# A delta-rule scan's walk: from one order of phases with fronts ahead to three interleaved threads of steps

## The chip, the cores and the metric

One Trainium2 chip, one core. The metric is the device time of the whole kernel in microseconds (us), the median of several runs. The kernel is one program of some 120,000 instructions that runs two blocks of a model one stage after another; only one stage, the function `rwkv_scan`, is changed. All data are 32-bit floats.

## What is computed

The stage computes the RWKV branch's delta rule over 2048 + 256 tokens, for 6 heads of 64 and 2 directions. Cut to its core:

```python
def step(S, inp):                       # one token
    w_t, k_t, v_t, kk_t, a_t = inp[:5]
    sa = jnp.einsum('bhvk,bhk->bhv', S, kk_t)
    S = (S * w_t[:, :, None, :] - sa[..., None] * (kk_t * a_t)[:, :, None, :]
         + v_t[..., None] * k_t[:, :, None, :])
    y = jnp.einsum('bhvk,bhk->bhv', S, inp[5]) if emit else None
    return S, y
```

The context (256 tokens) is scanned first and gives only a state; the 2048 latent tokens give outputs. Direction 1 runs over the tokens backwards.

## The kernel before

Tokens are taken in chunks of 128, so there are NS = 18 steps, 2 of context and 16 of latent tokens. In each step there are NU = 6 units `u`, one for each pair of heads `g` (NG = 3) and direction `d`. Within a chunk of 128 the rule is solved in two halves of 64 tokens, for two heads side by side, so that nearly all matmuls are 64x64 tiles of the array: four places, by head (input partitions) and half (output partitions) or the other way round.

A step of `rwkv_scan` (L1433) has three parts.

- **Fronts**, per unit: GpSimd scales the loaded tile (`scaled`, L1557), TensorE turns four 128x128 tiles into `gram` (`turned`, L1606 to L1615, `nc.tensor.transpose`, L1614), ScalarE copies them out (L1724), TensorE makes 12 or 16 small products of the unit in `gram` again (`grams`, L1617), VectorE masks and copies those out (L1755), and GpSimd makes the start of the inverse `W` from them (`start_of`, L1571). `gram` is one pair of PSUM banks: `turned` of a unit waits until VectorE has read the unit before (`m4_done`, L1612).
- **Doubling rounds**, per pair `g`, 5 levels: phase "z" (8 matmuls, 16 in the first level), a copy by ScalarE (L1731), phase "n" (12 matmuls, 8 in the last level), and on VectorE two predicated copies and a transpose (L1767, L1768, L1770; one copy, L1765, in the last level). Each `g` has its own pair of banks, `db[g]`.
- **Outputs**, per pair `g`: phase "x" (8 matmuls, ScalarE L1734), phase "p" (8 matmuls, VectorE L1776, then 32 matmuls into `gram`, ScalarE L1737), phases "f" and "s", one for each half of the chunk: 4 matmuls for the state and 4 for the output, then VectorE L1786 and L1789.

What sets the order: `walk` (L1484) goes through `PHASES` (L1446), for each phase through the three pairs, and each engine's program is written out by it in this same order. `AHEAD` (L1447) puts the fronts of the next step into the rounds: units 0 to 4 at "z" of levels 1 to 5, unit 5 at "n" of level 5; `turned` stands behind the phase of pair 0, `grams` behind that of pair 2. So the rounds of a step are interleaved with fronts of the next one, and the outputs of the step follow with nothing beside them but the other two pairs. In "p" of pair 0 TensorE waits for all fronts (L1683), since `gram` is used again there. SyncE loads `X` (two buffers) when VectorE has finished "p" of a pair (L1538), and stores `Y` per pair (L1545). Nothing is looped: all 18 steps are written out, so every matmul is an instruction of its own. All matmuls but the transposes go through one helper, so they have one line, L1604.

Of the kernel before, what the change touches and what calls it, by code (L numbers as in the profile page):

```python
# [14 lines left out]
P = 128  # L15
# [1417 lines left out]
def rwkv_scan(nc, R, E, masks, levels, eye, ident, YR):  # L1433
# [6 lines left out]
    LV = 6  # L1440
    X_I, X_AL, X_RH, X_BE, X_KA, X_V = range(6)
    K_AL, K_BE, K_KA, K_V, K_A, K_AR, K_KL, K_KR, K_AT, K_S0, K_Z, K_W0 = 0, 1, 2, 3, 4, 5, 6, 7, 8, 9, 10, 11
# [6 lines left out]
    PRODS, EVACS = 15, 18  # L1449

    with ExitStack() as ctx:
        s = Scope(nc, ctx, "rsc")
        X = [[s.sb(f"X{b}{u}", [P, 6, P]) for u in range(NU)] for b in range(2)]
# [5 lines left out]
        GY = [s.sb(f"GY{g}", [P, 2, 2, 2, HD]) for g in range(NG)]  # L1459
        Y = [s.sb(f"Y{g}", [P, 2, 2, HD]) for g in range(NG)]  # L1460
        S = [[s.sb(f"S{a}{g}", [P, 2, HD]) for g in range(NG)] for a in range(2)]
# [8 lines left out]
        x_in = [s.sems(f"x_in{b}", NU) for b in range(2)]  # L1470
        xe_ready, tl_full, tl_done, gram_full, m4_done, s0_ready, start_ready = (
            s.sem(n) for n in ("xe_ready", "tl_full", "tl_done", "gram_full", "m4_done", "s0_ready", "start_ready"))
        prod, evac, gy_done, y_out = (s.sems(n, NG) for n in ("prod", "evac", "gy_done", "y_out"))

        def scan(step):

            for n in range(NS):
                step(n // 2, n % 2, n >= NCX)

        def after(k, b):  # L1480

            return None if k == NLT // 2 and b == 1 else ((k, 1) if b == 0 else (k + 1, 0))

        def walk(k, b, emit, phase, turned, grams):  # L1484

            nxt = after(k, b)
            for i, (w, lev) in enumerate(PHASES):
                for g in range(NG):
                    phase(k, b, emit, w, lev, g)
                    if nxt and i in AHEAD and g == 0:  # L1490
                        turned(*nxt, AHEAD[i])
                if nxt and i in AHEAD:
                    grams(*nxt, AHEAD[i])

# [17 lines left out]
        with nc.Block() as block:  # L1512
            @block.sync
            def _(sp):
                def load(b, u, src):
                    x = X[b][u]
                    if u % 2 == 0:
                        sp.dma_start(x[:, X_AL:, :], src).then_inc(x_in[b][u], 16)
                        return
                    sp.dma_start(x[:, X_RH:, :], src[:, 1:, :]).then_inc(x_in[b][u], 16)  # L1520
# [3 lines left out]
                for dst, src in ((mk, masks), (lv, levels), (ey, eye), (idn, ident), (e, E)):  # L1524
                    sp.dma_start(dst[:], src).then_inc(const_in, 16)
                for b in range(2):
                    for u in range(NU):
                        m, d = divmod(u, 2)
                        c = NLT + b if d == 0 else NS - 1 - b
                        load(b, u, R[c, m, d])  # L1530

                def step(k, b, emit):
                    if k < NLT // 2:
                        for u in range(NU):
                            m, d = divmod(u, 2)
                            c = k * 2 + b if d == 0 else k * -2 + (NLT - 1 - b)
                            if d == 0:
                                sp.wait_ge(evac[m], k * (2 * EVACS) + (b * EVACS + 16))  # L1538
                            load(b, u, R[c, m, d])
                    if emit:  # L1540
                        for g in range(NG):
                            sp.wait_ge(evac[g], k * (2 * EVACS) + (b + 1) * EVACS)
                            for d in range(2):
                                tok = k * (2 * P) + (b - 2) * P if d == 0 else k * (-2 * P) + (NS - 1 - b) * P
                                sp.dma_start(YR[d, g * P:(g + 1) * P, tok:tok + P], Y[g][:, d, :, :].rearrange("p c t -> p (c t)")).then_inc(y_out[g], 16)  # L1545

                scan(step)
                for g in range(NG):
                    sp.wait_ge(y_out[g], 32 * (NLT + 1))

            @block.gpsimd
            def _(pool):
                for g in range(NG):
                    nc.gpsimd.memset(S[0][g][:], 0.0).then_inc(zeroed, 1)
                pool.wait_ge(const_in, 16 * 5)

                def scaled(k, b, u):  # L1557

                    f = k * (2 * NU) + (b * NU + u)
                    x = X[b][u]  # L1560
                    pool.wait_ge(x_in[b][u], (k + 1) * (16 if u % 2 == 0 else 48))
                    if f >= 2:
                        pool.wait_ge(tl_full, f - 1)
                    ends = e[:, u, k * 4 + 2 * b:k * 4 + 2 * b + 2]
# [6 lines left out]
                def start_of(k, b, u):  # L1571

                    g, d, f = u // 2, u % 2, k * (2 * NU) + (b * NU + u)
                    pool.wait_ge(m4_done, f + 1)
                    tk = TK[b][g]
                    if d == 0:
                        nc.gpsimd.tensor_tensor(tk[:, K_S0, d, :], tk[:, K_A, d, :], lv[:, 0, d, 0, :], ALU.mult).then_inc(s0_ready, 1)
                        pool.wait_ge(s0_ready, k * NU + b * NG + g + 1)
                    nc.gpsimd.tensor_tensor(W[b][g][:, d, :, :], tk[:, K_S0:K_AT - 1:-1, d, :], ey[:].unsqueeze(1).broadcast_to([P, 2, P]),
                                            ALU.add).then_inc(start_ready, 1)  # L1580

                def fronts(k, b):
                    scaled(k, b, 0)
                    scaled(k, b, 1)
                    for u in range(NU):
                        start_of(k, b, u)
                        if u + 2 < NU:
                            scaled(k, b, u + 2)

                def step(k, b, emit):  # L1590
                    nxt = after(k, b)
                    if nxt:
                        fronts(*nxt)

                fronts(0, 0)
                scan(step)

            @block.tensor
            def _(pe):
                pe.wait_ge(const_in, 16 * 5)  # L1600
                pe.wait_ge(zeroed, NG)

# [3 lines left out]
                def turned(k, b, u):  # L1606

                    f = k * (2 * NU) + (b * NU + u)
                    x = X[b][u]
# [21 lines left out]
                def phase(k, b, emit, w, lev, g):  # L1631
# [4 lines left out]
                    if w == "z":  # L1636
                        if lev == 1:
                            if g == 0:
                                pe.wait_ge(tl_done, k * (2 * NU) + (b + 1) * NU)
# [2123 lines left out]
```

## Time and profile before

| | |
|---|---|
| median of 3 runs | 5591.31 us (5584.62 to 5598.19) |
| span of the profiled execution | 5597.2 us |
| TensorE busy, whole kernel | 4914.9 us (88%) |
| the scan, first GpSimd work to last output | some 1036 to 1731 us of the span |
| TensorE granted clock, whole kernel | 0.943 |

The page gives no other time of the profiled execution than its span; of the three runs the highest, 5598.19 us, is 1.0 us over it. The page's first two parts give busy time for each engine and the span in 40 slices of 140 us; the scan covers slices 8 to 13 (1.0 is 10 tenths; a digit is a busy share in tenths). PE are TensorE's matmuls and PEld its weight loads, which overlap them; DVE is VectorE, ACT ScalarE, POOL GpSimd.
### The profile page before, as it was taken

What the parts mean: (1) busy time and instruction counts of PE and PEld (TensorE: products, weight loads), DVE (VectorE), ACT (ScalarE), POOL (GpSimd) and SP (SyncE); (2) the same over time, 40 slices, a digit from 0 to 9 for tenths busy, and PEclk for the clock granted to TensorE, in tenths of its full rate; (3) what the DMA queues carried; (4) which work ended last, traced back from release to release, by engine and by line L of the source; (5) the groups of instructions that cost most, each with busy time, mean ns of one, the idle gap of its engine ahead of it and who ended that gap; (6) DMA issues with size and microseconds to landing.
All of it is one profiled execution on the core that took longest, in us unless ns stands there. A gap on an engine that the chain in (4) does not pass through costs nothing. (4 is left out here: it accounts for less than half of the span.)

```text
span 5597.2 us, 120188 instructions
## 1 busy us (share of the span) xinstructions
PE 4914.9 (88%) x51393; PEld 3760.1 (67%) x51393; DVE 3410.5 (61%) x5671; ACT 1867.4 (33%) x3105; POOL 1317.3 (24%) x1186
## 2 busy tenths in 40 slices
PE   4899999788887885879999669999897999979989
PEld 1688888677776783668887434444486888766667
DVE  4346656455556875776991668888755000258877
ACT  2234444333334541332111334444404000126642
POOL 2211111232330000341000037777535111000012
PEclk6999999899998997989999879999998999979999
DMA  6434434222121104743322420000264121220135
GB/s 224 125 128 146 157 138 155 100 69 69 58 72 70 44 25 165 227 146 98 111 96 104 163 60 18 18 18 16 92 196 131 70 73 71 105 95 33 41 127 159
DMA packets 446653, 561.50 MB, mean 100 GB/s; under 512 B 82782, under 2 KB 337770, under 8 KB 434106
## 3 DMA queue, kind: packets, MB, share of 16 engines
q1 hardware_dynamic: 376060, 365.75, 21.2%
q10 hardware_dynamic: 54766, 130.88, 6.2%
q0 software_dynamic: 15312, 57.45, 2.6%
q8 instruction: 391, 6.41, 0.5%
q14 instruction: 124, 1.02, 0.1%
HBM read 350.86 MB, written 203.12 MB: 99 GB/s over the span
## 5 line engine op out<-in xcount | busy, mean ns | idle before, releaser
L164 PE MATMUL p_bank<-p_hT_high,p_w_high 128*128 128x512 f32 (+1 forms) x2744 | 1038.2, 378 | 7.8 <-PEq L37 7.8
L165 PE MATMUL p_bank<-p_hT_low,p_w_high 128*128 128x512 f32 (+1 forms) x2744 | 1030.3, 375 | 0.0
L166 PE MATMUL p_bank<-p_hT_high,p_w_low 128*128 128x512 f32 (+1 forms) x2744 | 1030.2, 375 | 0.0
L164 PEld LDWEIGHTS p_bank<-p_hT_high,p_w_high 128*128 128x128 f32 x2744 | 517.8, 189 | 109.8 <-issue 17.5
L166 PEld LDWEIGHTS p_bank<-p_hT_high,p_w_low 128*128 128x128 f32 x2744 | 517.6, 189 | 93.9
L165 PEld LDWEIGHTS p_bank<-p_hT_low,p_w_high 128*128 128x128 f32 x2744 | 517.9, 189 | 91.8
L3007 POOL TENSOR_TENSOR at_acc<-at_acc,at_p 128x512 f32<-128x512 f32 x256 | 414.5, 1619 | 124.9 <-ACT at_p L2943 102.1
L2943 ACT ACTIVATE at_p<-at_sc 128x1024 f32<-128x1024 f32 (+1 forms) x296 | 284.7, 1013 | 379.5 <-PE at_sc L2834 368.1
L3049 DVE TENSOR_REDUCE at_mx<-at_mb 128x2 f32<-128x1024 f32 (+1 forms) x280 | 342.1, 1222 | 51.1 <-PE at_mb L2845 50.8
L164 PE MATMUL o_bank<-o_w_high,o_m_high 128*128 128x512 f32 x800 | 314.5, 393 | 63.5 <-POOL o_m_low L158 63.5
L1046 DVE COPY p_o<-p_bank 128x512 f32<-128x512 f32 (+1 forms) x52 | 33.8, 651 | 466.7 <-PE p_bank L166 466.7
L165 PE MATMUL o_bank<-o_w_low,o_m_high 128*128 128x512 f32 x800 | 313.3, 392 | 0.0
L166 PE MATMUL o_bank<-o_w_high,o_m_low 128*128 128x512 f32 x800 | 313.1, 391 | 0.0
L1604 PE MATMUL rsc_db<-rsc_W,rsc_TK 64*64 64x64 f32 x8640 | 276.4, 225 | 37.3 <-issue 21.4
L2866 PE MATMUL at_ob<-at_p,at_V 128*64 128x512 f32 (+1 forms) x1184 | 283.3, 599 | 0.7 <-ACT at_osb L2950 0.7
L1604 PEld LDWEIGHTS rsc_db<-rsc_W,rsc_TK 64*64 64x64 f32 x8640 | 230.2, 135 | 77.0 <-issue 46.4
L2833 PE MATMUL at_sc<-at_Q,at_K 128*128 128x512 f32 (+1 forms) x592 | 247.5, 419 | 2.2 <-DMA at_Q<-attention_tops 2.2
L413 ACT COPY p_o<-p_bank 128x512 f32<-128x512 f32 (+1 forms) x147 | 82.2, 560 | 476.5 <-PE p_bank L166 466.0
L3081 DVE TENSOR_TENSOR at_acc<-at_acc,at_p 128x512 f32<-128x512 f32 x256 | 205.5, 803 | 55.8 <-ACT at_p L2943 49.4
L2834 PE MATMUL at_sc<-at_Q,at_K 128*128 128x512 f32 (+1 forms) x592 | 232.4, 394 | 0.0
L164 PEld LDWEIGHTS o_bank<-o_w_high,o_m_high 128*128 128x128 f32 x800 | 151.6, 189 | 97.3 <-POOL o_m_low L158 65.8
L1755 DVE TENSOR_TENSOR rsc_TK<-rsc_gram,rsc_mk 128x640 f32<-128x640 f32 x108 | 96.3, 892 | 197.2 <-PE rsc_gram L1604 197.2
(434 smaller groups left out, 10014.5 us busy)
## 6 DMA issues: line engine op xcount, KB each, us to landing
pT<-p_o ACTq DMA_DIRECT2D x128, 256.0 KB, 2.3
rwkv_chunks<-p_arr POOLq DMA_DIRECT2D x54, 512.0 KB, 5.4
o_z<-pT SPq DMA_DIRECT2D x50, 512.0 KB, 5.4
o_y<-y SPq DMA_DIRECT2D x50, 512.0 KB, 6.5
pT<-p_eo ACTq DMA_DIRECT2D x96, 256.0 KB, 2.0
rsc_X<-rwkv_chunks SPq DMA_DIRECT2D x54, 320.0 KB, 4.0
x<-o_o ACTq DMA_DIRECT2D x32, 512.0 KB, 2.8
o_x<-x SPq DMA_DIRECT2D x32, 512.0 KB, 4.7
```

Source lines behind the costliest of these rows:

```text
L164: nc.tensor.matmul(out, lhs[0], rhs[0], start=start, stop=False)
L165: nc.tensor.matmul(out, lhs[0], rhs[1], start=False, stop=False)
L166: return nc.tensor.matmul(out, lhs[1], rhs[0], start=False, stop=stop)
L1604: return nc.tensor.matmul(out, l, r, start=start, stop=stop)
L1755: nc.vector.tensor_tensor(dst, src, mk[:, u % 2, 0:items, :].unsqueeze(1).broadcast_to([P, 2, items, C]), ALU.mult).then_inc(m4_done, 1)
L2833: nc.tensor.matmul(sc[t % 2][:, h, 0:n], K1[kv][:, keys], Q1[b % NBUF][:, h, 0:n], start=True, stop=False)
L2834: m = nc.tensor.matmul(sc[t % 2][:, h, 0:n], K2[kv][:, keys], Q2[b % NBUF][:, h, 0:n], start=False, stop=True)
L2866: m = nc.tensor.matmul(ob[h * HD:(h + 1) * HD, 0:n], V[:, tiles[j], kv * HD:(kv + 1) * HD], pr[t % 4][:, h, 0:n], start=(j == 0), stop=(t ...
L2943: nc.scalar.activation(pr[t % 4][:, :, 0:n], sc[t % 2][:, :, 0:n], ACT.Exp, scale=SC).then_inc(exp_done, 1)
L3007: nc.gpsimd.tensor_tensor(acc[b % 2][:, 1, 0:n], acc[b % 2][:, 1, 0:n], pr[t % 4][:, 1, 0:n], ALU.add).then_inc(sum_b, 1)
L3049: r = nc.vector.reduce_max(mx[b % 2][:, :, t:t + nt, c], top_bank(m)[:, :, 0:nt * n].rearrange("p h (j k) -> p h j k", j=nt), AX)
L3081: nc.vector.tensor_tensor(acc[b % 2][:, 0, 0:n], acc[b % 2][:, 0, 0:n], pr[t % 4][:, 0, 0:n], ALU.add).then_inc(sum_a, 1)
```

## The change

The scan is ordered anew. Iteration `n` (0 to NS) has NI = 15 slots, one per level and pair. In each slot stand: `asked` (the former "z") of item i, `grown` (the former "n") of item i-1, then one part of the outputs of step n-1 (slots 0 to 8: `solved`, `moves`, `gains` of each pair, slots 9 and 10: the two halves of `state` for all pairs together), then from slot 3 on `turned` or `grams` of a unit of step n+1. The rounds alternate between two pairs of banks, `inv[0]` and `inv[1]`, whatever the pair; the outputs have `db`, the fronts `gram` (the fronts of step 0 use all four pairs of banks in turn). `turned` no longer uses four 128x128 transposes: it multiplies with the identity in 64x64 tiles, 16 matmuls for each unit. `X` has three buffers instead of two; `GY`, `Y` and `S` are one tile for all three pairs, so that a copy of a state or an output is one instruction on VectorE for all pairs; `Y` is stored with 2 DMAs per step instead of 6. SyncE loads the first two units ahead of the constants. Many waits become finer, with semaphores of their own. The matmuls of `asked`, `grown`, `solved`, `moves`, `gains`, `state` and `grams`, and the operations on VectorE, ScalarE and GpSimd behind them, are as many and as large as before, but for the merged ones named.

```diff
-    PHASES = [(w, b) for b in range(1, LV) for w in "zn"] + [("x", 0), ("p", 0), ("f", 0), ("s", 0)]
-    AHEAD = {0: 0, 2: 1, 4: 2, 6: 3, 8: 4, 9: 5}
+    NI = NG * (LV - 1)
+    FIRST_HALF, SECOND_HALF = 3 * NG, 3 * NG + 1
+    FRONTS_AT = 3
...
-        X = [[s.sb(f"X{b}{u}", [P, 6, P]) for u in range(NU)] for b in range(2)]
+        X = [[s.sb(f"X{b}{u}", [P, 6, P]) for u in range(NU)] for b in range(3)]
...
+        GY = s.sb("GY", [P, NG, 8, HD])
+        Y = [s.sb(f"Y{b}", [P, NG, 4, HD]) for b in range(2)]
+        S = [s.sb(f"S{a}", [P, NG, 2, HD]) for a in range(2)]
...
+        inv = [ctx.enter_context(nc.psum_tensor(f"rsc_inv{x}", [P, 2, NT], F32)) for x in range(2)]
+        db = ctx.enter_context(nc.psum_tensor("rsc_db", [P, 2, NT], F32))
         gram = ctx.enter_context(nc.psum_tensor("rsc_gram", [P, 2, NT], F32))
-        db = [ctx.enter_context(nc.psum_tensor(f"rsc_db{g}", [P, 2, NT], F32)) for g in range(NG)]
...
+        def front_banks(f):
+
+            return (inv[0], inv[1], db, gram, db, gram)[f] if f < NU else gram
...
+                def turned(n, u):
+
+                    f = n * NU + u
+                    x, to = X[n % 3][u], front_banks(f)
                     pe.wait_ge(xe_ready, f + 1)
-                    if f:
+                    if f >= NU:
                         pe.wait_ge(m4_done, f)
+                    elif f >= 4:
+                        pe.wait_ge(m4_done, f - 1)
                     for j, src in enumerate((x[:, X_AL, :], XE[u % 2][:, 0, :], XE[u % 2][:, 1, :], x[:, X_V, :])):
-                        t = nc.tensor.transpose(gram[:, 0, j * P:(j + 1) * P], src, idn[:])
+                        for cp, h in LANES:
+                            t = mm(to[CHUNKS[cp], h, j * C:(j + 1) * C], src[HEADS[h], CHUNKS[cp]], idn[HEADS[h], HEADS[h]])
                     t.then_inc(tl_full, 1)
...
+                def asked(i):
+
+                    n, lev, g = item(i)
+                    tk, wt, d = TK[n % 2][g], W[n % 2][g], inv[i % 2]
+                    if lev == 1:
+                        pe.wait_ge(start_ready, n * NU + 2 * g + 2)
+                        pe.wait_ge(tl_done, n * NU + 2 * g + 2)
+                    else:
+                        pe.wait_ge(w_ready, i - NG + 1)
+                    if i >= 2:
+                        if item(i - 2)[1] == LV - 1:
+                            pe.wait_ge(w_ready, i - 1)
+                        else:
+                            pe.wait_ge(n_taken, taken(i - 1))
...
+                def grown(i):
+
+                    n, lev, g = item(i)
+                    tk, wt, flat = TK[n % 2][g], W[n % 2][g], inv[i % 2][:].rearrange("p b t -> p (b t)")
+                    pe.wait_ge(z_taken, i + 1)
...
+                def solved(n, g):
+
+                    tk, wt = TK[n % 2][g], W[n % 2][g]
+                    pe.wait_ge(w_ready, n * NI + NI - NG + g + 1)
+                    if g:
+                        pe.wait_ge(gy_ready, n * NG + g)
+                    elif n:
+                        pe.wait_ge(st_ready, 2 * n)
+                        if emitted(n):
+                            pe.wait_ge(y_ready, 2 * emitted(n))
...
+                for n in range(NS + 1):
+                    for j in range(NI):
+                        i = n * NI + j
+                        if n < NS:
+                            asked(i)
+                        if 1 <= i <= NS * NI:
+                            grown(i - 1)
+                        if n:
+                            g, part = divmod(j, 3)
+                            if j < FIRST_HALF:
+                                (solved, moves, gains)[part](n - 1, g)
+                            elif j <= SECOND_HALF:
+                                state(n - 1, j - FIRST_HALF)
+                        if j >= FRONTS_AT and n + 1 < NS:
+                            u, part = divmod(j - FRONTS_AT, 2)
+                            (turned, grams)[part](n + 1, u)
...
+                def state(n, x):
+                    dve.wait_ge(st_full, 2 * n + x + 1)
+                    dve.wait_ge(gy_ready, n * NG + NG)
+                    sums, ys = (db[:, b, 0:NG * P].rearrange("p (g u k) -> p g u k", g=NG, u=2) for b in range(2))
+                    gs = GY[:, :, 0::6, :] if x == 0 else GY[:, :, 4:1:-2, :]
+                    nc.vector.tensor_tensor(S[1 - x][:], sums, gs, ALU.add).then_inc(st_ready, 1)
```

## Rows read from the trace of the kernel before

**Rows 1.** The page's busy times, and the 40 slices (TensorE).

```profile
PE 4914.9 (88%) x51393; PEld 3760.1 (67%) x51393; DVE 3410.5 (61%) x5671; ACT 1867.4 (33%) x3105; POOL 1317.3 (24%) x1186
...
PE   4899999788887885879999669999897999979989
```

**Rows 2.** Windows: columns are us; then each engine's busy us (xrecords); clock; DMA share.

```profile
1036.00:1731.00 695.00, 576.67 (x21504) 507.90 (x21504) 363.66 (x1074) 225.80 (x486) 205.01 (x378) 0.97 0.21 63
1036.00:1061.40 25.40, 14.91 (x191) 11.74 (x195) 4.39 (x5) 3.52 (x6) 10.45 (x20) 0.50 0.38 128
1170.00:1500.00 330.00, 279.58 (x10468) 245.98 (x10472) 178.69 (x530) 109.51 (x238) 99.99 (x184) 0.99 0.22 63
1100.00:1700.00 600.00, 506.42 (x19179) 446.80 (x19182) 323.66 (x957) 200.37 (x433) 180.61 (x332) 0.99 0.22 63
1716.80:1731.00 14.20, 9.77 (x394) 8.86 (x389) 5.56 (x17) 3.44 (x6) 0.00 (x0) 0.98 0.10 28
```

**Rows 3.** Instructions of L1789: durations, first and last start.

```profile
L1789 DVE TENSOR_TENSOR rsc_Y<-rsc_db,rsc_GY x48: 414/415/416, 1169.6 to 1728.3; 128x256 f32<-128x256 f32 x48
```

**Rows 4.** Longest waits, 1100 to 1700 us: us in total, times, longest.

```profile
PEld rsc_db L1604 <- issue: 69.3, 154, 2.7
...
PE rsc_db L1604 <- issue: 46.0, 53, 2.6
...
PE rsc_gram L1604 <- issue: 16.7, 19, 1.7
...
PE rsc_db L1604 <- DVE rsc_W L1770: 12.0, 34, 0.5
```

**Rows 5.** Timeline of TensorE around one stop: start, us, what [idle <-releaser].

```profile
1431.50 0.28 PE L1604 MATMUL rsc_gram<-rsc_TK 64*64 64x64 f32 x2
1433.17 0.28 PE L1604 MATMUL rsc_gram<-rsc_TK 64*64 64x64 f32 x3 [1.40 <-issue]
```

**Rows 6.** Windows as in rows 2, each from the end of one stop to the next.

```profile
1433.16:1437.66 4.50, 3.66 (x128) 3.52 (x127) 2.56 (x9) 0.59 (x1) 0.97 (x2) 1.00 0.81 234
1437.66:1441.50 3.84, 3.04 (x126) 2.66 (x127) 0.83 (x1) 2.23 (x4) 0.00 (x0) 1.00 0.34 97
1331.83:1335.67 3.84, 3.82 (x128) 3.12 (x127) 3.01 (x10) 1.48 (x4) 1.67 (x3) 1.00 0.02 4
1335.67:1339.52 3.85, 3.56 (x128) 3.04 (x128) 3.02 (x10) 1.01 (x4) 2.12 (x4) 1.00 0.02 4
...
1480.21:1484.05 3.84, 3.39 (x127) 2.88 (x128) 1.73 (x5) 1.51 (x4) 0.78 (x2) 1.00 0.02 4
1484.05:1487.62 3.57, 3.55 (x128) 3.05 (x127) 2.39 (x9) 1.61 (x4) 1.45 (x3) 1.00 0.02 5
```

**Rows 7.** Instruction queue of TensorE's DMA, 1100 to 1700 us: packets, MB, share.

```profile
q8 instruction: 150, 2.46, 1.7%
```

**Rows 8.** The same view, transposes of L1614 alone, over the scan.

```profile
1036.00:1731.00 695.00, 73.86 (x432) 47.46 (x432) 0.97 0.21 63
```

**Rows 9.** A dense stretch (products of phase p), same columns.

```profile
1427.29:1428.22 0.93, 0.93 (x72) 0.93 (x66) 0.67 (x2) 0.45 (x1) 0.18 (x1) 1.00 0.00 0
```

**Rows 10.** Groups of instructions, 1036 to 1731 us: xcount | busy us, mean ns | idle before.

```profile
L1579 POOL TENSOR_TENSOR rsc_W<-rsc_TK,rsc_ey 128x256 f32<-128x256 f32 x108 | 78.7, 728 | 143.7 <-DVE rsc_TK L1755 139.5
...
L1567 POOL TENSOR_TENSOR rsc_XE<-rsc_X,rsc_e 128x256 f32<-128x256 f32 x108 | 66.4, 615 | 0.0
...
L1565 POOL TENSOR_TENSOR rsc_X<-rsc_ey,rsc_e 128x128 f32<-128x128 f32 x108 | 43.3, 401 | 90.8 <-DMA rsc_X<-rwkv_chunks 90.7
...
L1776 DVE TENSOR_TENSOR rsc_PQ<-rsc_db,rsc_X 128x256 f32<-128x256 f32 x108 | 40.8, 420 | 56.8 <-PE rsc_db L1604 56.8
...
L1737 ACT COPY rsc_GY<-rsc_gram 128x512 f32<-128x512 f32 x54 | 31.6, 586 | 81.5 <-PE rsc_gram L1604 81.5
...
L1786 DVE TENSOR_TENSOR rsc_S<-rsc_db,rsc_GY 128x128 f32<-128x128 f32 x108 | 30.8, 289 | 59.4 <-PE rsc_db L1604 59.3
L1734 ACT ACTIVATE rsc_X<-rsc_db 128x512 f32<-128x512 f32 x54 | 28.6, 597 | 29.9 <-PE rsc_db L1604 29.8
```

More of the change, by code:

```diff
@@ L1522, in load @@
                         sp.dma_start(x[:, X_AL, other(t)], src[:, 0, t]).then_inc(x_in[b][u], 16)
[L1524 removed]
+                for u in range(2):
+                    load(0, u)
+                for dst, src in ((e, E), (ey, eye), (idn, ident), (mk, masks), (lv, levels)):
                     sp.dma_start(dst[:], src).then_inc(const_in, 16)
[L1526 to L1530 removed]
@@ L1532, in step @@
[L1532 to L1545, printed above, removed]
@@ L1547, in _ @@
-                scan(step)
-                for g in range(NG):
-                    sp.wait_ge(y_out[g], 32 * (NLT + 1))
+                for u in range(2, NU):
+                    load(0, u)
+                for n in range(1, 3):
+                    for u in range(NU):
+                        load(n, u)
+                for n in range(NS):
+                    if n + 3 < NS:
+                        for u in range(NU):
+                            if u % 2 == 0:
+                                sp.wait_ge(pq_ready, NG * n + u // 2 + 1)
+                            load(n + 3, u)
+                    if n >= NCX:
+                        sp.wait_ge(y_ready, 2 * emitted(n + 1))
+                        for d in range(2):
+                            tok = (n - NCX) * P if d == 0 else (NS - 1 - n) * P
+                            sp.dma_start(YR[d, :, tok:tok + P].rearrange("(g p) t -> p g t", p=P),
+                                         Y[n % 2][:, :, 2 * d:2 * d + 2, :].rearrange("p g c t -> p g (c t)")).then_inc(y_out[n % 2], 16)
@@ L1716, in _ @@
-                scan(lambda k, b, emit: walk(k, b, emit, phase, turned, grams))
+                                at = g * P + u * HD
+                                last = mm(db[q, 0, at:at + HD], PQ[g][q, u, cp, 0, :], S[x][q, g, u, :])
+                    last.then_inc(st_full, 1)
+                    if n < NCX:
+                        return
+                    if x:
+                        pe.wait_ge(y_ready, 2 * emitted(n) + 1)
+                    for g in range(NG):
+                        for u in range(2):
+                            cp = x if u == 0 else 1 - x
+                            for q in HEADS:
+                                at = g * P + u * HD
+                                last = mm(db[q, 1, at:at + HD], S[x][q, g, u, :], PQ[g][q, u, cp, 1, :])
@@ new lines, in gains @@
+                def gains(n, g):
+                    act.wait_ge(gy_full, n * NG + g + 1)
+                    nc.scalar.copy(GY[:, g, :, :].rearrange("p (c x) k -> p c (x k)", c=2), db[:, :, 0:2 * P]).then_inc(gy_ready, 1)
+                act.wait_ge(const_in, 16 * 5)
+                for u in range(NU):
+                    turned(0, u)
+                for n in range(NS + 1):
+                    for j in range(NI):
+                        if n < NS:
+                            asked(n * NI + j)
+                        if n and j < FIRST_HALF and j % 3 != 1:
+                            (solved, None, gains)[j % 3](n - 1, j // 3)
+                        if j >= FRONTS_AT and n + 1 < NS and (j - FRONTS_AT) % 2 == 0:
+                            turned(n + 1, (j - FRONTS_AT) // 2)
@@ new lines, in _ @@
+                dve.wait_ge(const_in, 16 * 5)
+                for u in range(NU):
+                    grams(0, u)
+                for n in range(NS + 1):
+                    for j in range(NI):
+                        i = n * NI + j
+                        if 1 <= i <= NS * NI:
+                            grown(i - 1)
+                        if n and j < FIRST_HALF and j % 3 == 1:
+                            moves(n - 1, j // 3)
+                        elif n and FIRST_HALF <= j <= SECOND_HALF:
+                            state(n - 1, j - FIRST_HALF)
+                        if j >= FRONTS_AT and n + 1 < NS and (j - FRONTS_AT) % 2:
+                            grams(n + 1, (j - FRONTS_AT) // 2)
```

351 lines of the change are left out of this document (154 added, 197 removed).

## The prediction

> **What bounds the kernel now.** I read the page first: TensorE is the busiest engine of the kernel, 88% of the span, and busy 9 tenths in each slice of the scan [rows 1]. Then the view by windows: the scan takes 695 us, from 1036 to 1731; TensorE is busy for 577 us of it, VectorE for 364, ScalarE for 226, GpSimd for 205 [rows 2], so the last three have room. The first output add starts at 1169.6 us and the last one at 1728.3 [rows 3]; there are three per step and 16 steps with outputs, so 15 steps lie between them, less some 1 us, an estimate, from the first pair of a step to its last: (558.7 - 1) / 15 = 37.2 us per step.
>
> Next the waits, in the steady 600 us from 1100 to 1700. What one looks for in a scan is TensorE waiting for VectorE's new `W`. That is 12 us. TensorE's matmuls wait 46.0 + 16.7 = 63 us for "issue", for nothing that the profile shows [rows 4]. The timeline shows one of these stops: it falls between two products of one and the same phase, with no semaphore between them, 1.40 us idle [rows 5]. So I took windows from the end of one stop to the end of the next. Each holds 253 to 256 records, matmuls and weight loads together (a few can be missing from a trace), whatever is computed in it, and no window is shorter than 3.57 us; 3.84 us comes again and again [rows 6]. TensorE's instruction queue brought 150 packets, 2.46 MB, in the 600 us [rows 7]: 16 KB each, one for 38361 / 150 = 256 of the records of rows 2. So TensorE gets its code in blocks of 256 instructions and stops at the end of a block when the next one is not there. 600 / 150 = 4.00 us per block is the rate at which the scan runs, and 37.2 / 4.00 = 9.3 blocks make a step (43008 records [rows 2] / 256 / 18 = 9.33). If 3.84 us is the least that a block takes in the long run, 35.8 of the 37.2 us of a step are the supply of code. The kernel is bound by how many instructions TensorE has, not by what they compute.
>
> The Trainium skill says otherwise: Runtime: NRT & Kernel Launch, Instruction fetch mechanics, has code streamed in blocks of 256 instructions and the crossing from one block to the next mostly hidden. The block size agrees with the trace, the hiding does not. By that rule the sum below would be that of the first rival.
>
> **The change, part by part.**
> - *Transposes.* Before, a unit has 4 transposes, one matmul record and one weight load each: 432 and 432 records in the scan [rows 8]. After, it has 16 products with the identity, each two of both kinds like all products of L1604: 64 records for 8, so 56 x 108 = 6048 more, 43008 + 6048 = 49056 in all, or 191.6 blocks for 168.0. This is the main term: 23.6 more blocks, 14%. What the products themselves take is less than before: the transposes keep TensorE busy for 73.9 us / 108 = 0.68 us a unit [rows 8], and 32 matmul records at the rate of a dense stretch, 0.93 us / 72 = 12.9 ns [rows 9], take 0.41 us. That is 29 us of TensorE's time saved, and it is worth nothing while the code is late.
> - *Three threads, own banks.* This takes away waits for VectorE and ScalarE. Those shown are 12 us for `W` [rows 4]; they lie in time in which a block would be on its way anyway. I count nothing; bounds 0 and -12 us.
> - *Merged adds, `Y` DMAs 6 to 2 per step, third `X` buffer.* VectorE has 364 of 695 us [rows 2]. The loads of `X` show as 91 us in which GpSimd waits [rows 10], but TensorE's wait for GpSimd is not among its long ones [rows 4], and the third buffer only gives them more time. One add for the states of all pairs, now 0.29 us for each pair [rows 10], is at most 3 x 0.29 long. I count nothing; the cover is the code supply, and without it these are still on engines half idle.
> - *More waits.* `asked` now waits on two or three semaphores, on TensorE's queue, ahead of `grown` and everything behind it. What a wait costs as an instruction no row shows. Below: 0. Above: one more instruction for each of some 20 waits per step, 360 in all, 1.4 blocks, 5.5 us. I take 0.
> - *Start.* Before, 25.4 us pass from the first GpSimd work to the first round, at half the clock [rows 2], with one `gram` for six units in turn. With four pairs of banks the next limit is GpSimd: 0.40 + 0.61 + 0.73 us and half of an operation that I put at 0.4 to 0.5, 2.0 us a unit [rows 10], 12 for six, and 4 for the first load and the last products: 16 us.
> - *End.* Before, the last outputs lie in the 14.2 us from 1716.8 on [rows 2], three pairs side by side in their own banks. After, iteration NS has no rounds beside it and the pairs go through one `db` in turn: ScalarE 0.60, VectorE 2 x 0.42, ScalarE 0.59 [rows 10], products of about 0.45, 0.45 and 0.93 (gains have 64 matmul records, x and p 16 wider ones), five hand-overs of 0.2: some 4.9 us a pair, 15 for three, 3 for the two states. An estimate: 18 us.
>
> **The sum.** Fronts of step 0 (6 units of some 120 records: 2.8 blocks) and the last outputs (768 records: 3 blocks) are in start and end; 191.6 - 5.8 = 185.8 blocks lie between. Price of a block: ends 3.57 us, the shortest row, and 4.50, the longest [rows 6]; the mean now is 4.00 [rows 7] with some waits in it. I take 3.9, between 3.84, the value that repeats, and 4.00. So 185.8 x 3.9 = 725 us, with start and end 759, for 695 now: +64 us. The profiled execution has a span of 5597.2 us, 5.9 over the median of 5591.3 and 1.0 under the highest of the three runs; 5597 + 64 = 5661 against it, 5655 us as a median. At 3.75 us a block it would be 5627, at 4.2 5711: the forecast's own range is 5625 to 5715.
>
> **Rivals.**
> - *The stops are an accident of this order (faster).* If a block can come sooner when threads keep the queue moving, TensorE's own work decides. Now it is busy 279.6 of 330 us, 31.5 us a step [rows 2]; less 0.27 x 6 for the transposes, 29.9. The body is 185.8 / 10.65 = 17.4 steps, 522 us; with start and end 556, 139 less: 5452 us. With a stop of 63 / 150 = 0.42 us left at each block, 10.65 x 0.42 = 4.5 us a step, it is 634: 5530 us. For it: waits for `W` fall away, and the unsaturated engines could use the room. Against it: windows with quite different work last the same 3.84 us [rows 6]. 18%. The Trainium skill speaks for this rival twice: the section quoted above, and TensorEngine Tiling (Array Packing), Key Properties, by which a change of the array's tiling drains it; all such changes go here, and the measured 0.68 against 0.41 us a unit agrees with that.
> - *A block takes 3.57 us (no change).* That is the shortest row between two stops. 185.8 x 3.57 = 663, with start and end 697, +2: 5593 us. Against it: 3.84 is seen four times in six rows. The point of no change is 661 / 185.8 = 3.56 us. 9%.
> - *One pair of banks for outputs holds up TensorE's queue (slower still).* `solved` of the next pair waits for ScalarE's copy of `gains`, two slots of nothing else are too short, and each of nine parts stops the queue for 0.5 us: 4.5 us x 18 = 81 us on top: 5735. For it: ScalarE's copies take 0.6 us behind products of 0.45. Against it: between two parts stand `asked`, `grown` and a front, some 1.2 us of work, and the waits would run while a block is on its way. 5%.
> - *The change doesn't do what it says.* The identity products are written out like all others, so the count of records is sure; nothing else here can fail to take effect.
>
> **How the numbers follow.** Forecast 68%, 5655 us. A measurement of this kernel tells some 0.2%, 11 us, from no change; that is 5580 to 5602. Faster: the first rival and a little of the second, 19%. Same: 8%. Slower: forecast, third rival, 73%. The range takes in the forecast and the cases of no change and of the third rival at its lower side, and the upper edge of the first rival: 5560 to 5730.
>
> **What would show it.** TensorE's records in the scan 49056; the instruction queue with some 192 packets in the scan, one per 3.8 to 4.0 us; windows from stop to stop of 256 records, again not under 3.57 us; "issue" by far the largest wait of TensorE, over 100 us, and waits for VectorE near none; 41 to 42 us per step; transposes' group gone. The prediction is wrong if blocks come in under 3.5 us through the scan, or if stops come at other counts than 256.

## The result, and the profile after

The changed kernel takes 5686.75 us in the median of 4 runs (5684.25 to 5689.91), the old one 5592.64 us with a fourth run added (5584.62 to 5598.19): 94 us more, ratio 1.0171 (95% interval 1.0157 to 1.0186). Slower was forecast, 5655 us with 5560 to 5730.

The page of the changed kernel, first its parts 1 and 2 (the second is cut to TensorE's busy tenths, in slices of 142 us):

```profile
span 5688.1 us, 126361 instructions
## 1 busy us (share of the span) xinstructions
PE 4920.2 (86%) x54417; PEld 3788.8 (67%) x54417; DVE 3413.7 (60%) x5583; ACT 1867.6 (33%) x3105; POOL 1316.7 (23%) x1184
## 2 busy tenths in 40 slices
PE   4899999777775886788999759999897999979989
```

TensorE is busy for as long as before, 4920 us for 4915, with 3024 matmuls more. In slices 8 to 13, the scan, it went from 7 and 8 tenths [rows 1] to 7, and 5 in the last, in which the scan ends: it does more instructions and is less often busy. (The prediction reads 9 tenths in each slice of the old scan off rows 1. The string has 7 or 8 there, and 577 of 695 us [rows 2] are 83%. TensorE was idle for more of the time than that sentence says; the prediction's sums do not use the 9.)

The view by windows, columns as in rows 2: the scan, its start up to the first round, the steady stretch, and what follows the last round.

```profile
1038.00:1816.60 778.60, 575.55 (x24528) 529.49 (x24528) 365.52 (x986) 226.96 (x486) 203.25 (x378) 0.96 0.19 56
1038.00:1057.40 19.40, 12.41 (x360) 11.75 (x364) 4.39 (x5) 3.51 (x6) 9.32 (x18) 0.68 0.71 241
1100.00:1700.00 600.00, 444.42 (x19035) 411.07 (x19038) 283.19 (x766) 175.91 (x378) 158.13 (x294) 0.96 0.20 58
1798.20:1816.60 18.40, 10.63 (x391) 8.59 (x386) 4.94 (x11) 3.55 (x6) 0.00 (x0) 1.00 0.01 3
```

The scan takes 778.6 us, from 1038.0 to 1816.6, where it took 692.7 (1036 to 1728.7, the end of the last add of rows 3). It has the 2 x 24528 = 49056 records that were counted ahead. The start fell from 25.4 us [rows 2] to 19.4; the end, which took 11.9 us from the last round on, takes 18.4. These two cancel. In the steady 600 us there are 38073 records, for 38361 before [rows 2]: the same stream of instructions at the same speed, but a step is longer.

TensorE's instruction queue, in the steady 600 us and then in the whole scan (packets, MB, share):

```profile
q8 instruction: 150, 2.46, 1.7%
```

```profile
q8 instruction: 193, 3.16, 1.7%
```

150 blocks in 600 us, exactly as in rows 7: 4.00 us per block. In the whole scan 193 blocks; 49056 / 256 is 191.6, and the rest are waits that are instructions of their own, which the counts of matmul and weight-load records leave out.

Windows from the end of one stop to the end of the next, columns as in rows 6:

```profile
1366.94:1370.70 3.76, 3.12 (x127) 2.87 (x127) 2.40 (x6) 0.86 (x2) 0.22 (x1) 1.00 0.01 4
1370.70:1374.60 3.90, 2.73 (x126) 2.49 (x127) 1.71 (x4) 1.23 (x3) 1.66 (x3) 1.00 0.37 105
1406.36:1410.41 4.05, 3.00 (x127) 2.85 (x126) 2.57 (x6) 0.37 (x1) 2.12 (x4) 1.00 0.28 80
1410.41:1414.26 3.85, 3.15 (x127) 3.07 (x128) 1.84 (x5) 0.86 (x2) 0.00 (x0) 1.00 0.02 4
...
1258.31:1261.72 3.41, 2.66 (x127) 2.51 (x128) 1.55 (x6) 1.72 (x4) 0.00 (x0) 1.00 0.36 99
1261.72:1265.09 3.37, 2.61 (x128) 2.48 (x127) 2.36 (x7) 0.37 (x1) 1.01 (x2) 1.00 0.27 82
```

The first four hold 253 to 255 records; with the one to three waits that the trace has in each as instructions of their own, every one of them holds 256. They last 3.76 to 4.05 us, though the order of the work in them is another. The last two lie between stops as well and last 3.4 us: single blocks come faster than the shortest of rows 6, 3.57 us, though "not under 3.57 us" was among the signs named ahead. TensorE is busy for 2.7 to 3.2 us of each of the four, where it was 3.0 to 3.8 [rows 6]: it now has everything at hand sooner, and stands still for longer at the end of the block.

The longest waits, 1100 to 1700 us (us in total, times, longest):

```profile
DVE rsc_W L1814 <- PE rsc_inv L1592: 209.7, 127, 5.0
...
PE rsc_inv L1592 <- issue: 67.4, 56, 2.9
...
PE rsc_gram L1592 <- issue: 37.2, 33, 3.1
...
PE rsc_db L1592 <- issue: 34.5, 34, 2.1
...
PE rsc_inv L1592 <- DVE rsc_W L1815: 6.7, 20, 0.4
```

TensorE's matmuls wait 139 us for "issue", for 63 before, and 7 us for VectorE's new `W`, for 12 [rows 4]. VectorE waits for TensorE.

The adds to `Y`, first and last of all, then the last one for the first half of a step that still has rounds beside it:

```profile
L1840 DVE TENSOR_TENSOR rsc_Y<-rsc_db,rsc_GY x32: 557/558/560, 1194.3 to 1816.0; 128x384 f32<-128x384 f32 x32
```

```profile
1789.10 0.56 DVE L1840 TENSOR_TENSOR rsc_Y<-rsc_db,rsc_GY 128x384 f32<-128x384 f32 x1
```

There are 14 steps between 1194.3 and 1789.1 us, so 42.5 us per step, for 37.2; 41 to 42 had been named ahead.

### The profile page after: what moved, and what is told of

It is laid out like the page before. It is cut to its first block and busy times, and to the rows that moved or that the text cites. A ratio compares the mean times of both kernels' runs of the same rounds, so it can differ in the third digit from the quotient of the medians.

```text
span 5688.1 us, 126361 instructions
## 1 busy us (share of the span) xinstructions
PE 4920.2 (86%) x54417; PEld 3788.8 (67%) x54417; DVE 3413.7 (60%) x5583; ACT 1867.6 (33%) x3105; POOL 1316.7 (23%) x1184
## 5 line engine op out<-in xcount | busy, mean ns | idle before, releaser
L1592 PE MATMUL rsc_inv<-rsc_W,rsc_TK 64*64 64x64 f32 x8640 | 288.6, 227 | 79.5 <-issue 60.8
L1592 PEld LDWEIGHTS rsc_inv<-rsc_W,rsc_TK 64*64 64x64 f32 x8640 | 247.8, 138 | 99.1 <-issue 93.7
L1814 DVE COPY_PREDICATED rsc_W<-rsc_lv,rsc_inv 128x128 f32<-128x128 uint32 x216 | 64.7, 299 | 258.6 <-PE rsc_inv L1592 258.2
```

Of the source, the lines that this page charges most:

```text
L1592: return nc.tensor.matmul(out, l, r, start=start, stop=stop)
```

## Experiments

The theory: in the scan TensorE gets its code in blocks of 256 instructions at some 4.0 us each, so the count of instructions sets the time, not what they do. The main rival: the new order costs it, by its waits and its one pair of banks for outputs. Another, that each instruction simply takes its 4.00 us / 256 = 15.6 ns to issue, does not fit rows 9, where 138 records take 0.93 us, 6.7 ns each, nor the stops at every 256. All medians below are of 4 or more runs; the old kernel beside them had medians from 5592.7 to 5595.5 us.

**Undo the products with the identity, keep the new order.**

```diff
-                        for cp, h in LANES:
-                            t = mm(to[CHUNKS[cp], h, j * C:(j + 1) * C], src[HEADS[h], CHUNKS[cp]], idn[HEADS[h], HEADS[h]])
+                        t = nc.tensor.transpose(to[:, 0, j * P:(j + 1) * P], src, idn[:])
```

> The new order with the four 128x128 transposes per unit put back: 6048 of 49056 TensorE records fewer, 23.6 blocks of 256. Theory of code supply (a block of 256 instructions comes every 4.0 us whatever is in it): 23.6 x 4.0 = 94 us less than the changed kernel, 5592 us, the old kernel's time, with 42 us per iteration going to about 37. Rival (the new order's waits and its single pair of banks for outputs cost the time): no gain, 5687 us, or up to 29 us more, since a unit's transposes kept TensorE busy 0.68 us for 0.41 of the products: 5687 to 5716.

Measured: 5624.23 us, ratio to the old kernel 1.0057 (1.0040 to 1.0074). That is 62.5 us under the changed kernel, two thirds of the 94 expected. The direction is the theory's; the rival's 5687 to 5716 is out. But some 31 us stay with the new order. Its steady window, its instruction queue there, its waits, and its whole scan:

```profile
1100.00:1700.00 600.00, 485.35 (x18687) 430.95 (x18678) 317.10 (x859) 197.93 (x422) 177.02 (x328) 0.99 0.21 60
```

```profile
q8 instruction: 147, 2.41, 1.6%
```

```profile
PE rsc_db L1592 <- issue: 39.4, 37, 2.5
PE rsc_inv L1592 <- issue: 37.5, 43, 2.3
...
PE rsc_gram L1592 <- issue: 11.4, 15, 1.5
PE rsc_inv L1592 <- DVE rsc_W L1814: 10.1, 34, 0.4
```

```profile
1036.60:1749.00 712.40, 568.76 (x21504) 503.16 (x21504) 364.45 (x986) 229.25 (x486) 203.56 (x378) 0.97 0.21 61
```

37365 records in 600 us against 38361 before: the stream is 2.6% slower, 4.08 us per block, and 10 us of waiting for VectorE stand in it besides 88 us for the code in the three rows above. The end is 6 to 9 us longer here too, as in the changed kernel. One more thing is in the last row: TensorE is busy for 569 us of this scan and for 576 of the changed one, so the 29 us of its time that the products were to save do not show.

**Put the products into the old order.** `turned` in the old kernel gets the 16 products, and ScalarE's copy reads them where they now lie; nothing else changes.

```diff
-                        t = nc.tensor.transpose(gram[:, 0, j * P:(j + 1) * P], src, idn[:])
+                        for cp, h in LANES:
+                            t = mm(gram[CHUNKS[cp], h, j * C:(j + 1) * C], src[HEADS[h], CHUNKS[cp]], idn[HEADS[h], HEADS[h]])
```

> The old order and banks, with only the transposes replaced by 16 identity products per unit. Code supply: 23.6 blocks more, +94 us over the old kernel's 5593: 5687 us, as slow as the changed kernel. Rival (the order costs the time): the products free 0.27 us of TensorE per unit, 5564 to 5593 us.

Measured: 5674.30 us, ratio 1.0141 (1.0124 to 1.0158): 81.6 us over the old kernel, from this one edit, where 94 were expected. Its instruction queue, 1100 to 1700 us:

```profile
q8 instruction: 152, 2.49, 1.8%
```

152 blocks, 3.95 us each. So of the 94 us the products make 82 in the old order and 62 in the new one; the order makes 12 with the products and 31 without. Each of these differences is uncertain by some 10 us. Per block of the 23.6 that is 3.5 and 2.6 us, less than the 3.95 to 4.08 at which blocks come. Array time that the products do save could be in that gap; nothing here separates it.

**More instructions for the same columns.** In the changed kernel each product with the identity is split in two.

```diff
-                        for cp, h in LANES:
-                            t = mm(to[CHUNKS[cp], h, j * C:(j + 1) * C], src[HEADS[h], CHUNKS[cp]], idn[HEADS[h], HEADS[h]])
+                        for part in range(2):
+                            for cp, h in LANES:
+                                half = slice(h * HD + part * 32, h * HD + (part + 1) * 32)
+                                at = j * C + part * 32
+                                t = mm(to[CHUNKS[cp], h, at:at + 32], src[HEADS[h], CHUNKS[cp]], idn[HEADS[h], half])
```

> The changed kernel with each identity product split in two of 32 columns: the same columns through the array, 6912 records more, 27.0 blocks. Code supply: +108 us, 5795 us. Rival (TensorE's own work): the same number of columns, so 5687 us, at most 5715 if a product has some fixed time of its own.

Measured: 5794.75 us, ratio 1.0355 (1.0338 to 1.0372): 108.0 us over the changed kernel, where 108 were expected (that close by chance: the intervals are some 10 us wide to each side). This is the cleanest of the tests: same order, same columns, only the count changes. Its windows and its instruction queue:

```profile
1100.00:1700.00 600.00, 426.99 (x19122) 397.20 (x19124) 248.47 (x675) 156.53 (x332) 138.01 (x257) 0.96 0.18 52
```

```profile
q8 instruction: 150, 2.46, 1.7%
```

150 blocks in 600 us again, with TensorE busy for 427 us where the old kernel had 506.

**Instructions that are no matmuls.** In the old kernel, 8 waits that are long fulfilled stand ahead of each z and n phase on TensorE's queue, 4320 in all.

```diff
+                    if w in "zn":
+                        for _ in range(8):
+                            pe.wait_ge(zeroed, NG)
```

> The old kernel with 8 waits more that are already fulfilled ahead of each z and n phase on TensorE's queue: no product, no column more. If each is an instruction, 240 per step, 4320 in all, 16.9 blocks. Code supply: +67 us, 5660 us, with stops every 256 instructions of any kind, so every 229 or so matmul records and weight loads in the rounds. Rival (matmuls and weight loads alone count): within 15 us of 5593.

Measured: 5673.55 us, ratio 1.0148 (1.0131 to 1.0165): +80 us, for 67 expected. The number is near, but the edit did less than the expectation says. The head lines of the two pages, the old kernel's and then this one's, and this one's instruction queue over its scan (1035.5 to 1803.8 us):

```profile
span 5597.2 us, 120188 instructions
```

```profile
span 5673.6 us, 122348 instructions
```

```profile
q8 instruction: 176, 2.88, 1.6%
```

There are 2160 instructions more, not 4320: in the trace each of them waits for two semaphores at once, so 8 waits became 4 instructions. That is 8.4 blocks, not 16.9, and the queue brought 176 blocks in the scan where the old kernel's 43008 records make 168. Three windows from stop to stop (columns as in rows 2):

```profile
1306.67:1310.66 3.99, 3.23 (x120) 2.75 (x120) 1.15 (x4) 2.33 (x4) 0.00 (x0) 1.00 0.28 78
1351.58:1356.11 4.53, 3.58 (x116) 2.99 (x116) 3.08 (x10) 1.23 (x3) 2.12 (x4) 1.00 0.02 4
1356.11:1360.14 4.03, 2.75 (x120) 2.63 (x120) 2.78 (x9) 0.37 (x1) 1.66 (x3) 1.00 0.01 4
```

They hold 240, 232 and 240 records, 16 or 24 fewer than a block, and the trace has 16, 25 and 16 waits of their own in them. So the block counts instructions of any kind; that the run shows. It does not show that a wait costs what a matmul costs. 8.4 blocks at 4.00 us are 34 us of the 80; the 2160 instructions took 37 ns each, more than twice the 15.6 of an instruction in the steady stream. The queue brought 142 blocks in the steady 600 us, 4.23 us each. Why they came more slowly, and with it the other 46 us, is open.

**Take the loads away.** The changed kernel without the loads of `X` from the fourth step on; later steps compute on the data of the first three. (A first form, e4, that kept each step's own decay ends, the `ends` of the last two lines below, gave non-finite numbers and so no time.)

```diff
                 for n in range(NS):
-                    if n + 3 < NS:
-                        for u in range(NU):
...
-                            load(n + 3, u)
...
-                    pool.wait_ge(x_in[n % 3][u], (n // 3 + 1) * (16 if u % 2 == 0 else 48))
+                    if n < 3:
+                        pool.wait_ge(x_in[n % 3][u], 16 if u % 2 == 0 else 48)
...
-                    ends = e[:, u, 2 * n:2 * n + 2]
+                    ends = e[:, u, 2 * (n % 3):2 * (n % 3) + 2]
```

> The changed kernel without the loads of X from the fourth step on (steps 4 to 18 compute on the data and decay ends of the first three; the rest of the input is left out); TensorE's instructions are the same. Code supply at a rate of its own: 5687 us, within 10. Code supply that is slowed by other transfers: in the changed kernel's trace 34 of 150 blocks of the steady 600 us have over 400 KB of loads in their time and take 4.3 us for 3.87, 15 us per 600, so some 20 us less, 5667 us. Rival (waiting for the loads sets the time): over 50 us less.

Measured: 5668.67 us, 18 us under the changed kernel. Its windows and its instruction queue:

```profile
1100.00:1700.00 600.00, 440.83 (x19736) 404.11 (x19735) 293.60 (x796) 181.65 (x390) 163.50 (x304) 1.00 0.05 13
```

```profile
q8 instruction: 156, 2.56, 1.8%
```

The share of the DMA engines fell from 0.20 to 0.05, and 156 blocks came for 150: 3.85 us each. So other transfers slow the supply, by 4% in this stretch; the 18 us are 2.4% of the body of the scan. Waiting for a load cannot explain it: in the changed kernel no engine waits for one in the steady 600 us. The granted clock went from 0.96 to 1.00 too, and its part is not separated, but in the changed kernel's four windows above, all at clock 1.00, the two with loads in them (105 and 80 GB/s) took 3.90 and 4.05 us and the two without 3.76 and 3.85. Without the loads the mean is 3.85 us, near the 3.84 of rows 6; single blocks still come faster.

**What the new order is good for.** In both orders the transposed `W` of direction 1 is made by VectorE in levels 1 to 4, no longer by 4 products per pair and level. This gives up 3456 records and loads VectorE more. The edit in the new order (which has the old transposes here); in the old order it is the same with its own semaphores:

```diff
-                        if lev < LV - 1:
-                            for t in CHUNKS:
-                                at = 5 * P + h * HD
-                                mm(flat[t, at:at + HD], wt[other(t), 1, 0, HEADS[h]], tk[other(t), K_Z, 1, HEADS[h]])
...
-                        nc.vector.copy_predicated(w0[:, 0, :], made_of[:, 0, :], new[:, 0, :]).then_inc(w_half, 1)
-                        nc.vector.copy_predicated(w0[:, 2:4, :], made_of[:, 2:4, :], new[:, 3::2, :]).then_inc(n_taken, 1)
-                        dve.wait_ge(w_half, taken(i + 1))
-                        nc.vector.transpose(w0[:, 1, :], w0[:, 0, :]).then_inc(w_ready, 1)
+                        nc.vector.copy_predicated(w0[:, 0::2, :], made_of[:, 0::2, :], new[:, 0::3, :]).then_inc(n_taken, 1)
+                        dve.wait_ge(n_taken, taken(i + 1))
+                        nc.vector.transpose(w0[:, 1, :], w0[:, 0, :])
+                        nc.vector.transpose(w0[0:C, 3, :], w0[C:P, 2, :])
+                        nc.vector.transpose(w0[C:P, 3, :], w0[0:C, 2, :]).then_inc(w_ready, 1)
```

> The kernel of e1_new_order_old_transposes, in which direction 1 gets its transposed W in levels 1 to 4 from VectorE (two transposes of 64 partitions each) and no longer from 4 products per pair and level: 192 TensorE records per step fewer, 3456 in all, 13.5 blocks; VectorE works about 1.33 us per pair and level instead of 1.0. Code supply: 13.5 x 4.0 to 4.1 = 54 us under the 5624 us of e1, 5570 us, under both kernels; 8.6 blocks, 34.4 to 35 us per step, still over VectorE's 26. Rival (something of the order's own, such as VectorE's chain or the one pair of banks for outputs, had become the bound): 5610 us or more.

> The old kernel with the same transposed W from VectorE: 13.5 blocks fewer as well. Code supply alone: 5593 - 54 = 5539 us. Rival (the old order then waits for VectorE, whose chain of three pairs and a front takes 3 x 1.33 + 0.89 = 4.9 us per level for 4.2 now, some 3 us per step more): 5593 us or up to 5600. Between the two if both bind in turn.

Measured: new order 5596.93 us, ratio 1.0006 (0.9997 to 1.0016), 27 us under e1, half of what the code supply alone gives; old order 5756.10 us, ratio 1.0294 (1.0277 to 1.0311), 156 us over the highest value expected. In neither order does the time lie where the theory or its rival put it. Windows, queue and waits of the new order:

```profile
1100.00:1700.00 600.00, 502.42 (x18103) 446.26 (x18105) 439.93 (x1107) 206.38 (x444) 178.32 (x331) 1.00 0.21 62
```

```profile
q8 instruction: 143, 2.34, 1.6%
```

```profile
DVE rsc_W L1809 <- PE rsc_inv L1592: 95.6, 107, 2.4
...
PE rsc_inv L1592 <- issue: 23.7, 32, 1.8
PE rsc_gram L1604 <- DVE rsc_TK L1798: 23.7, 35, 0.9
PE rsc_db L1592 <- DVE rsc_PQ L1820: 22.5, 43, 0.9
PE rsc_db L1592 <- issue: 14.4, 22, 2.0
```

and of the old one:

```profile
1100.00:1700.00 600.00, 442.25 (x14545) 390.68 (x14545) 360.25 (x939) 170.88 (x356) 148.47 (x274) 0.93 0.18 54
```

```profile
q8 instruction: 114, 1.87, 1.3%
```

```profile
PE rsc_db L1604 <- DVE rsc_W L1767: 110.0, 144, 1.0
...
PE rsc_db L1604 <- issue: 20.6, 21, 1.6
PE rsc_gram L1604 <- issue: 14.0, 14, 1.9
```

In the new order VectorE is busy 440 of 600 us, a block takes 4.20 us, and TensorE waits 46 us for VectorE (23.7 + 22.5) and 38 us for code (23.7 + 14.4): several limits bind in turn. In the old order a block takes 5.26 us, 110 us go to waiting for the last of VectorE's transposes, and the code is late for 35 us only. It is 159 us slower than the new order with this load, and 31 us faster without it. The likely reason: beside the rounds of its three pairs the old order has only fronts of the next step, so a longer chain on VectorE is waited for at each level, where the new order has the outputs of the step before to put in between. That the wait is VectorE's is in the rows; that the interleaving is what hides it is argued from the order of the code. The step of the old order grew from 37.2 to 45.1 us, by 8 us and not by the 3 that I had worked out from VectorE's own times. The granted clock of 0.93 may be part of it; the rest is open.

**Fewer instructions, no new load on VectorE.** In the old kernel the start of the inverse of direction 1 is made from the product already there, by two GpSimd multiplications that write to the other half; 4 products per odd unit go, and with them a part of VectorE's masking.

```diff
-                    for cp, h in LANES if u % 2 else ():
-                        last = mm(gram[rows_of(u % 2, CHUNKS[cp]), h, 5 * C:6 * C], x[HEADS[h], X_BE, CHUNKS[cp]], x[HEADS[h], X_AL, rows_of(u % 2, CHUNKS[cp])])
...
+                        for x, t in enumerate(CHUNKS):
+                            nc.gpsimd.tensor_tensor(tk[other(t), K_S0, d, :], tk[t, K_A, d, :], lv[t, 0, d, 0, :], ALU.mult).then_inc(s0_ready, 1)
...
-                    items = 5 + u % 2
+                    items = 5
```

> The old kernel, in which the start of the inverse of direction 1 is no longer made by 4 products per unit but by two GpSimd multiplications of 64 partitions that write to the other half; 48 TensorE records per step fewer, 864 in all, 3.4 blocks, and 1.2 us of GpSimd per pair more. Code supply: 13.5 us under the old kernel, 5580 us for 5593. Rival (the front's longer chain through GpSimd is waited for): 5593 us or more.

Measured over 10 runs: 5582.71 us, ratio 0.9975 (0.9966 to 0.9985), 12.8 us under the old kernel, 13.5 expected. This is the fastest version of the study and beats both kernels. VectorE's shorter masking, some 7 us of its work in the scan, is in it as well; the two are not separated.

The same in the new order, with the two ways to split the work between TensorE and VectorE (g2: VectorE's transposes in levels 1 to 4; g3: in levels 1 and 2):

> The kernel of f1_new_order_fewer_instructions with the same start of the inverse by GpSimd: 3.4 blocks fewer than in f1, and VectorE's masking of direction 1 falls from 768 to 640 columns, 0.13 us x 54 = 7 us less. Code supply: 14 us under f1's 5597 us, 5583 us. If VectorE and not the code has become the bound in f1: 7 us less, 5590 us. Rival (neither, but the order's hand-overs): 5597 us.

> The kernel of g2, but with VectorE's transposes for direction 1 in levels 1 and 2 alone, the products in levels 3 and 4: 1728 records more than g2, 6.75 blocks, and some 0.33 us x 6 per step less on VectorE. Code supply alone: 27 us over g2, or 10.1 blocks of 4.05 us under e1: 5583 us against e1's 5624. If VectorE was the bound in f1 and g2, g3 is no slower than g2: 5575 to 5583 us. Rival: 5610 us, if g2's gain came from somewhere else.

Measured: g2 5590.94 us, ratio 0.9992 (0.9983 to 1.0001); g3 5588.15 us, ratio 0.9985 (0.9976 to 0.9994). Their steady windows, g2 and then g3:

```profile
1100.00:1700.00 600.00, 499.06 (x17964) 443.39 (x17967) 437.44 (x1120) 209.45 (x450) 222.81 (x428) 1.00 0.21 62
```

```profile
1100.00:1700.00 600.00, 500.15 (x18595) 443.68 (x18599) 381.99 (x1012) 207.69 (x446) 222.25 (x428) 0.99 0.21 62
```

g2 is 6 us under f1, or 8 if each is taken against the old kernel's runs beside it. That is near the 7 us of VectorE's shorter masking, but the intervals do not shut out the 14 of the code. g3 is the clearer of the two: it has 1728 records more than g2, 27 us by the code alone, and is no slower, though it lies above the range of 5575 to 5583 us that was expected for it. VectorE is busy 382 us there for 437. Against e1, g3 has 10.1 blocks fewer and is 36 us faster (39 against the runs beside each), for 41 expected: down to its 8.8 blocks per step the count of instructions still sets the time. Below that, with VectorE's further transposes, VectorE binds as well, and trading one for the other gains nothing.

## Why the prediction was right, and by how much it was off

- **What bounds the kernel.** Right. The stops stand at every 256 instructions, and the time follows the count: +108 us for 27 blocks of products with the same columns (4.0 us each), +82 for 23.6 (3.5), -13 for 3.4 taken out (3.8), -62 for 23.6 taken out of the new order (2.6). f3's +80 us for 8.4 blocks is more than the count gives, and f1 and f2 show where the rule ends.
- **The main term, 23.6 blocks more.** Right: 49056 records. That 23.6 x 4.00 us is 94 us, the whole difference measured, is in part luck: the products make 62 to 82 us of it, the order the rest. That the transposes' dearer time on the array is worth nothing is not shown either way. The saving of 29 us was worked out from 0.41 us a unit, an estimate from a dense stretch; TensorE's busy time in the scan did not fall (569 us in e1, 576 with the products), and the 62 and 82 us leave room for some worth.
- **The price of a block, 3.9 us.** Too low. 740.8 us lie between start and end of the changed scan, for 193 - 5.8 = 187 blocks: 3.96. Over 186 blocks that is 11 us of the miss. The range of 3.57 to 4.50 held it. The steady rate, 4.00, had been in rows 7; it is what I should have taken, and I took a value between it and the 3.84 of single windows in the belief that the 4.00 had the kernel's own waits in it. It has the loads' traffic in it, as e4b shows, and that stays. The sum also set this price against an old scan that was taken as measured, at its own 4.00.
- **Waits, taken as 0, upper bound 1.4 blocks.** The upper bound was near: 193 packets for 191.6. Another 5.5 us. f3 shows by itself that waits fill blocks, and that they can cost more than their share of a block.
- **Start 16 us, end 18 us.** 19.4 and 18.4: 4 us more in all.
- **The rest.** The profiled executions are 5688.1 - 5597.2 = 91 us apart, where 64 were forecast. The terms above make 20 of the 27 us between; 2 more come from my window of the old scan, 695 for 692.7, and 5 lie outside the scan. The medians are 94 us apart.
- **"Three threads, own banks: nothing, bounds 0 and -12 us."** The sign was not covered. With equal transposes the new order is 12 us slower (5686.75 for e2's 5674.30) or 31 us slower (e1's 5624.23 for 5592.7). Its end is 6.5 us longer and its start 6.0 us shorter. Its extra waits, 285 instructions of their own in the trace, 1.1 blocks more than the old order has, cost 4 to 5 us as blocks and some 11 at f3's 37 ns. In e1 a block takes 4.08 us instead of 4.00, over 164 blocks 13 us. Why it does is open.
- **First rival, that the stops are an accident of the order (18%).** Fell: they come at each 256 instructions in every kernel here. The Trainium skill (Runtime: NRT & Kernel Launch, Instruction fetch mechanics) gives the block as 256 instructions, and f3's windows agree; that the crossing is mostly hidden does not hold in this scan, where the waits for "issue" make 139 of 600 us. The prediction also gave 0.68 against 0.41 us a unit as measured support for a draining array; only the 0.68 is measured, and no run here tests that rule by itself.
- **Second rival, 3.57 us a block (9%).** Fell: single blocks came as fast and faster (3.37 and 3.41 us above), the mean of none of these kernels did; the lowest is e4b's 3.85.
- **Third rival, the outputs' pair of banks (5%).** Not seen as a wait of its own in the changed kernel; the code is late first. With fewer instructions it comes up: in f1 TensorE waits 22.5 us for VectorE's `rsc_PQ`, made from that pair.

Where the expected gain went is the other half of the answer: the new order does hide more of VectorE's work, as f1 against f2 shows by 159 us (no run loads ScalarE in this way), but in the old kernel that work was hidden already behind the supply of code, so the gain bought room on engines that nobody waited for, and the products with the identity, that came with it, added to the one thing that was short.

## What to carry to other kernels

Where TensorE runs many small products, count its instructions of every kind, waits included, divide by 256 and compare with the instruction queue's packets in the same stretch; if stops for "issue" recur at that distance, the count sets the time (2.6 to 4.0 us a block for the products put in or taken out here), until another engine's chain binds as well. Replacing one wide instruction by many small ones was a loss here, though an estimate gave the array less to do. An order that overlaps better pays only once the supply of code is not the limit, and should be tested with the load on the other engines that it is meant to hide.

## What the runs showed of the hardware that was not expected

- A block of 256 instructions took 3.85 us in the mean with the DMA engines 5% busy, and 3.92 to 4.08 us with them 18 to 22% busy, in the kernels where code was the main wait (before, after, e1, e2, e3, g1: 150, 150, 147, 152, 150 and 153 blocks in 600 us). The granted clock was 1.00 in the first and 0.96 to 0.99 in the others.
- Waits of their own count in the 256. 8 fulfilled waits in a row became 4 instructions, and these cost more than a matmul's 15.6 ns when code is short: 2160 of them made 80 us, 37 ns each.
- VectorE's 32-bit transpose of 64 partitions x 128 took 305 ns in f1, and one of 128 partitions 312 ns: half the partitions save 7 ns.
